# A written-out order for attention's operations in a hybrid encoder layer

**Trace summary.** How to read it: one execution, slowest core, us unless ns; L and a number is a source line. 1 busy time by engine, 2 the same in 40 slices (tenths; PEclk the granted TensorE clock), 3 DMA queues, 4 the chain that set the end, 5 groups by cost and what they waited for, 6 DMA issues and landing times.

```text
span 361.9 us, 5903 instructions; the slowest of 8 cores (351.0 to 361.9 us)
## 1 busy us (share of the span) xinstructions
PE 339.6 (94%) x2182; PEld 314.8 (87%) x2182; DVE 251.5 (69%) x458; ACT 221.1 (61%) x424; POOL 28.6 (8%) x35
## 2 busy tenths in 40 slices
PE   7799998999999967997899989999999999999995
PEld 6587886788898946877899989999999999999995
DVE  2694566978784558484248879888888888676752
ACT  3891675997776464485147777666666666545430
POOL 3000000101012707000200000000000000000000
PEclk9899999999999995599579999999999999999999
DMA  7975612434514321413825558777777777676700
GB/s 181 320 246 171 197 60 82 161 105 161 185 45 128 103 75 50 123 55 136 272 58 168 163 172 288 256 223 227 221 221 222 234 219 228 205 258 203 209 22 22
DMA packets 21067, 60.40 MB, mean 167 GB/s; under 512 B 2368, under 2 KB 4928, under 8 KB 21040
## 3 DMA queue, kind: packets, MB, share of 16 engines
q1 hardware_dynamic: 21040, 60.04, 53.3%
HBM read 59.22 MB, written 0.81 MB: 166 GB/s over the span
## 4 chain that ended last, share of the span: by engine, by line
PE 77%; ACT 8%; DVE 7%; DMA 4%; issue 3%; SPq 0%; ACTq 0%; DVEq 0%
PE bank L1457 29%; PE bank L1458 13%; PE bank L379 7%; PE bank L381 7%; PE bank L380 7%; PE bank L1297 3%; DMA x_raw<-x_win 2%; PE bank L1367 2%; PE bank L1311 2%; PE bank L1279 2%; DMA w_raw<-panels 1%; ACT probs L681 1%; ACT w_hi L613 1%; DVE probs L973 1%; PE bank L1374 1%
## 5 line engine op out<-in xcount | busy, mean ns | idle before, releaser
L928 DVE TENSOR_TENSOR w_lo<-w_raw,w_hi 128x1024 fp32r<-128x1024 f32 (+1 forms) x88 | 107.8, 1227 | 28.9 <-ACT w_hi L613 28.0
L613 ACT ACTIVATE w_hi<-w_raw 128x1024 fp32r<-128x1024 f32 (+1 forms) x89 | 93.0, 1047 | 25.9 <-PE bank L1458 19.9
L1457 PE MATMUL bank<-x_hl,w_hi 128*128 128x396 f32 x352 | 103.6, 365 | 1.2 <-DVE w_lo L928 1.2
L1458 PE MATMUL bank<-x_hl,w_lo 128*128 128x198 f32 x352 | 89.6, 254 | 0.0
L1457 PEld LDWEIGHTS bank<-x_hl,w_hi 128*128 128x128 f32 x352 | 66.2, 188 | 1.5 <-DVE w_lo L928 1.5
L1458 PEld LDWEIGHTS bank<-x_hl,w_lo 128*128 128x128 f32 x352 | 67.4, 191 | 0.0
L1457 PE MATMUL bank<-hidden_hl,w_hi 128*128 128x396 f32 x176 | 51.5, 363 | 0.0
L1458 PE MATMUL bank<-hidden_hl,w_lo 128*128 128x198 f32 x176 | 44.7, 254 | 0.0
L379 PE MATMUL bank<-xh,w_hi 128*128 128x198 f32 (+3 forms) x128 | 42.6, 333 | 1.3 <-DVE root L891 0.8
L381 PE MATMUL bank<-xh,w_lo 128*128 128x198 f32 (+3 forms) x128 | 40.1, 313 | 0.0
L380 PE MATMUL bank<-xl,w_hi 128*128 128x198 f32 (+3 forms) x128 | 40.1, 313 | 0.0
(11 more groups left out here) (132 smaller groups left out, 564.7 us busy)
## 6 DMA issues: line engine op xcount, KB each, us to landing
w_raw<-panels SPq DMA_DIRECT2D x91, 512.0 KB, 4.6
x_raw<-x_win SPq DMA_DIRECT2D x7, 416.0 KB, 10.7
bias<-table_a SPq DMA_DIRECT2D x8, 200.0 KB
bias<-table_b SPq DMA_DIRECT2D x8, 200.0 KB
bias<-table_a SPq DMA_DIRECT2D x8, 196.0 KB
bias<-table_b SPq DMA_DIRECT2D x8, 196.0 KB
x_res<-x_win SPq DMA_DIRECT2D x1, 792.0 KB, 7.5
y_out<-y_sb SPq DMA_DIRECT2D x8, 99.0 KB, 2.9
```

The source lines that it names most:

```text
L613: act.activation(hi_lo(p)[0][:, cols], raw(p)[:, cols], ACT.Copy).then_inc(w_hi_done, 1)
L928: dve.tensor_tensor(lo[:, cols], raw(p)[:, cols], f32(hi[:, cols]), ALU.subtract).then_inc(w_lo_dve, 1)
L1457: pe.matmul(out, w[0], hl.rearrange("p a q -> p (a q)"), start=start, stop=False, skip_group_check=True)
L1458: return pe.matmul(out[:, 0:NQ], w[1], hl[:, 0, :], start=False, stop=stop, skip_group_check=True)
```

**Timings so far.**

- median of 3 runs: 363.23 us (361.61 to 364.2)
- profiled execution: its time: 364.05 us
- span of its slowest core (4); of its fastest (3): 361.9 us; 351.0 us
- busy on core 4: TensorE, VectorE, ScalarE, GpSimd: 339.6, 251.5, 221.1, 28.6 us
- chain that ended last: TensorE, ScalarE, VectorE, DMA: 77%, 8%, 7%, 4%

**Computes.**

```python
h = _rmsnorm(x, norm1_g)
qa, ka, va, qb, kb, vb = jnp.split(h @ w_in, SPLITS, axis=-1)      # D_MODEL 1024
# qa, ka, qb and kb: _rmsnorm of each head, with gains qn_a_g, kn_a_g, qn_b_g, kn_b_g
oa = _neighbourhood_attn(qa, ka, va, rpb_a)       # group A: 8 heads of 64, window of 8 x 16 + meta keys
ob = _windowed_gqa(qb, kb, vb, t5_table, sink_b)  # group B: 8 heads, 2 key heads, +-128 keys, sink
mix = jnp.concatenate([_rmsnorm(oa, outn_a_g), _rmsnorm(ob, outn_b_g)], axis=-1)
x = x + mix @ w_out
h = _rmsnorm(x, norm2_g)
x = x + (jax.nn.silu(h @ w_gate) * (h @ w_up)) @ w_down            # D_FF 2816
```

**Change tried.** The loops over `n` on ScalarE, VectorE and TensorE are replaced by a written-out list of calls on each. The operations are the same; `step_piece(s, at, k0, k1)` now takes any run of the eight row blocks of a projection, `group_high` takes one chunk, and `vb_low` waits for two and then three of `vb_high` where it waited for three and then two. The loads' order on SyncE and GpSimd's work stay as they are. Parts of the lists:

```diff
             def vb_low(t):
-                dve.wait_ge(v_hi, CHUNKS + (3 if t < 3 else B_CHUNKS))
+                dve.wait_ge(v_hi, CHUNKS + (2 if t < 2 else B_CHUNKS))
...
 @blk.scalar
-            for n in range(UNITS + 4):
-                if n >= 5 and n % 2 == 1:
-                    out_half((n - 5) // 2)
-                if n < UNITS:
-                    exponent(n)
-                for t in vb_chunks(n):
-                    vb_high(t)
...
-                if n == UNITS:
-                    weight_hi(OUT0 + W_RING)
             group_square(1, 0)
...
+            exponent(15)
+            step_square(12)
+            probs_high(14)
+            probs_high(15)
+            vb_high(0)
+            vb_high(1)
+            exponent(16)
+            vb_high(2)
+            out_half(5)
+            vb_high(3)
+            vb_high(4)
+            exponent(17)
+            exponent(18)
+            probs_high(16)
+            step_square(13)
...
+            exponent(31)
+            out_half(13)
+            probs_high(30)
+            probs_high(31)
+            out_half(14)
+            group_high(2)
+            weight_hi(OUT0 + 3)
+            out_half(15)
+            weight_hi(OUT0 + 4)
+            weight_hi(OUT0 + 5)
             group_square(1, 0)
...
 @blk.vector
+            highest(18)
+            vb_low(0)
+            vb_low(1)
+            vb_low(2)
+            out_sum(5)
+            vb_low(3)
+            vb_low(4)
+            highest(19)
+            probs_low(16)
...
+            highest(30)
+            highest(31)
+            probs_low(28)
+            probs_low(29)
+            group_inverse(1)
+            out_sum(13)
+            group_scale(2)
+            probs_low(30)
+            probs_low(31)
...
 @blk.tensor
-            for n in range(UNITS):
-                if n + 2 < UNITS:
-                    scores(n + 2)
...
-                loop_piece(2 * n + 1)
-                turn(n)
-                loop_piece(2 * n + 2)
...
-                if n >= UNITS - OUT_EARLY:
-                    out_group_a(n - UNITS + OUT_EARLY, FREE_CHUNKS, False)
-                if n >= 3 and n % 2 == 1:
-                    values((n - 3) // 2)
...
+            scores(17)
+            turn(15)
+            step_means(12)
+            step_piece(13, 0, 0, 1)
+            scores(18)
+            step_piece(13, 0, 1, 6)
+            scores(19)
+            turn(16)
+            step_piece(13, 0, 6, 8)
+            values(6)
+            turn(17)
+            scores(20)
+            step_means(13)
+            values(7)
...
+            turn(28)
+            out_group_a(0, FREE_CHUNKS, False)
+            scores(31)
+            turn(29)
+            values(13)
+            out_group_a(1, FREE_CHUNKS, False)
+            turn(30)
+            turn(31)
+            values(14)
+            group_turn(1)
             out_group_a(0, SCORE_CHUNKS, True)
-            group_turn(1)
-            values(2 * HEADS - 1)
+            values(15)
             out_group_a(1, SCORE_CHUNKS, True)
```

More of the change, by code:

```diff
@@ L336, in encoder_slice @@
         FFN0 = OUT0 + len(OUT)
+        STEP0 = len(V_PANELS)
         def slot(p, ring, long):
@@ L708, in _, with va_high @@
             act.activation(rs_wide[:, :], rs_wide[:, :], ACT.Exp, scale=-0.5).then_inc(rs_done, 1)
[L709 to L713, removed]
+            def va_high(t):
+                if t == 0:
+                    act.wait_ge(rs_kept, 1)
+                    act.wait_ge(cleared, 1)
                 src, dst, rs = va_parts(t)
                 value_high(dst[:, :, 0:HD], src, rs).then_inc(v_hi, 1)
[L716 to L724, removed]
             def probs_high(n):
@@ new lines, in group_high @@
+            def group_high(c):
+                act.wait_ge(mix_scaled, c + 1)
+                act.activation(mixh[:, c, :], mix_of(c), ACT.Copy).then_inc(mix_hi, 1)
+            weight_hi(STEP0 + 2)
+            weight_hi(STEP0 + 3)
+            va_high(0)
+            va_high(1)
+            step_square(0)
+            va_high(2)
+            va_high(3)
+            weight_hi(STEP0 + 4)
+            step_square(1)
+            step_root(0)
+            step_high(0)
+            step_root(1)
@@ new lines, in _ @@
+            step_square(2)
+            step_high(1)
+            weight_hi(STEP0 + 5)
+            step_square(3)
+            step_root(2)
+            weight_hi(STEP0 + 6)
+            step_high(2)
+            step_root(3)
+            exponent(0)
+            step_high(3)
+            step_square(4)
+            exponent(1)
+            probs_high(0)
+            exponent(2)
+            weight_hi(STEP0 + 7)
+            step_square(5)
+            exponent(3)
+            probs_high(1)
+            step_root(4)
@@ new lines, in _ @@
+            weight_hi(STEP0 + 8)
+            step_high(4)
+            step_square(6)
+            step_root(5)
+            probs_high(2)
+            probs_high(3)
+            exponent(4)
+            step_root(6)
+            exponent(5)
+            step_high(5)
+            weight_hi(STEP0 + 9)
+            step_square(7)
+            weight_hi(STEP0 + 10)
+            exponent(6)
+            probs_high(4)
+            step_root(7)
+            out_half(0)
+            step_square(8)
+            step_high(6)
@@ new lines, in _ @@
+            exponent(7)
+            step_high(7)
+            probs_high(5)
+            step_root(8)
+            step_square(9)
+            out_half(1)
+            probs_high(6)
+            weight_hi(STEP0 + 11)
+            step_square(10)
+            weight_hi(STEP0 + 12)
+            step_root(9)
+            exponent(8)
+            out_half(2)
+            step_root(10)
+            exponent(9)
+            probs_high(7)
+            probs_high(8)
+            step_high(8)
+            step_high(9)
@@ new lines, in _ @@
+            exponent(10)
+            step_square(11)
+            probs_high(9)
+            step_high(10)
+            weight_hi(STEP0 + 13)
+            probs_high(10)
+            exponent(11)
+            out_half(3)
+            step_root(11)
+            probs_high(11)
+            exponent(12)
+            exponent(13)
+            probs_high(12)
+            exponent(14)
+            out_half(4)
+            probs_high(13)
+            exponent(15)
+            step_square(12)
+            probs_high(14)
@@ new lines, in _ @@
+            probs_high(15)
[10 more added lines that the diff above has]
+            step_square(13)
+            out_half(6)
+            probs_high(17)
+            exponent(19)
+            out_half(7)
+            exponent(20)
+            probs_high(18)
+            probs_high(19)
+            exponent(21)
@@ new lines, in _ @@
+            exponent(22)
+            out_half(8)
+            step_root(13)
+            probs_high(20)
+            probs_high(21)
+            exponent(23)
+            group_square(0, 0)
+            probs_high(22)
+            probs_high(23)
+            group_square(0, 1)
+            out_half(9)
+            exponent(24)
+            exponent(25)
+            step_high(13)
+            exponent(26)
+            out_half(10)
+            probs_high(24)
+            group_root(0)
+            probs_high(25)
@@ new lines, in _ @@
+            exponent(27)
+            out_half(11)
+            probs_high(26)
+            exponent(28)
+            group_high(0)
+            probs_high(27)
+            out_half(12)
+            group_high(1)
+            exponent(29)
+            probs_high(28)
+            probs_high(29)
+            exponent(30)
+            exponent(31)
[5 more added lines that the diff above has]
+            weight_hi(OUT0 + 3)
@@ L794, in _ @@
+            out_half(15)
+            weight_hi(OUT0 + 4)
+            weight_hi(OUT0 + 5)
             group_square(1, 0)
             group_square(1, 1)
-            weight_hi(OUT0 + W_LONG)
+            group_high(3)
             group_root(1)
[L798 to L801, removed]
+            weight_hi(OUT0 + 6)
+            group_high(4)
+            group_high(5)
+            group_high(6)
@@ L803, in _ @@
+            group_high(7)
+            weight_hi(OUT0 + 7)
             for b in range(4):
@@ L957, in _ @@
                               ALU.mult, ALU.add).then_inc(ms_done, 1)
-            weight_lo(5)
-            weight_lo(6)
+            weight_lo(STEP0 + 1)
             dve.wait_ge(rs_turned, 1)
@@ L963, in _, with va_low @@
             dve.wait_ge(rs_kept, 1)
-            for t in range(CHUNKS):
+            def va_low(t):
                 dve.wait_ge(v_hi, t + 1)
@@ L1031, in group_low @@
                 dve.tensor_tensor(mixl[:, c, :], mix_of(c), f32(mixh[:, c, :]), ALU.subtract).then_inc(mix_lo, 1)
[L1033 to L1073, removed]
@@ new lines, in _ @@
+            dve.wait_ge(gains_ready, 1)
+            weight_lo(STEP0 + 2)
+            va_low(0)
+            va_low(1)
+            weight_lo(STEP0 + 3)
```

(286 more changed lines are left out.)

65 lines of the change are left out of this document (2 added, 63 removed).

**After the run.** The edit saved 5.6% of the run time.

The kernel takes 342.06 us (median of 4 runs, 341.51 to 357.53), the kernel before beside it 362.74 us (361.61 to 364.2): a ratio of 0.9435, with a 95% interval of 0.9394 to 0.9475. The spans of the eight cores, which lay between 351.0 and 361.9 us, now lie between 336.3 and 339.6 us.

What follows compares the result with a forecast made beforehand. TensorE was taken to bound about 45 to 190 us, except where it waits for attention's softmax chain. Gains of together 9.5 us, less 0.5 us for new waits, gave 363.2 - 9 = 354.2 us, range 346 to 361.5.

Steps and rivals of the forecast that it cites:

- Step 1: 124 to 145 us, waits for low halves behind vb's split: 2 us of idle time and 2 us of clock back.
- Step 2: Full-speed work lost at lowered clock, 4.8 us (124 to 145) and 6.8 us (165 to 190): 2 and 3.5 us back.
- Step 3: Up to 124 us TensorE is nearly full, so only 0.5 us is gained.
- Step 4: 165 to 190 us, waits for a weight panel and probabilities: 1.5 us of idle time and 3.5 us of clock back.
- Step 5: New waits made by the change, 0.5 us taken off the gains.
- the strongest way to no gain: Waits only move and TensorE drops its clock elsewhere, so 364 us; chance of a time within 1%: 0.15.

**Why the prediction was wrong, and what was right in it.**

**The main cause** is the order of the three engines' operations within the eight units with which group B begins. These units went from 30.1 to 17.4 us on every core, 12.7 of the 25.6 us that core 4 gained. With the new order from there on alone, and the old one in group A, they took 17.2 us and the kernel 348.55 us; with the new order in group A alone they took 30.4 us. In the old order VectorE stood 10.2 us before half outputs and halves of vb that ScalarE was late with, TensorE waited 5.1 us for low halves and a row maximum from VectorE, and its clock fell to 1.2 GHz. In the new order TensorE waits 0.7 us there. VectorE's waits alone are not the cause: new lists on ScalarE and VectorE took them away and left the kernel at 0.996 of before, with 13.3 us of VectorE waiting for scores. TensorE's list has to go with them; whether it would do alone wasn't tried, but its later values alone, in the kernel before, brought nothing.

**Step 1, the first stretch, was mis-sized.** The prediction gave 124 to 145 us a gain of 2 us of idle time and 2 us of clock. The eight units that it lies in gained 12.7 us, less 1.5 us on core 4 (up to 3.4 us on others) given back in units 24 to 31. The step had TensorE's own waits (5.6 us idle, 4.8 us of clock) as what could be had and took under half of it, as though half the waits would stay. But the engines there worked 24.4, 17.3 and 14.7 of 30 us (TensorE, VectorE, ScalarE), part of TensorE's at half speed: none was near its limit, and the new order does the same in 17 us, with 16.3, 16.3 and 14.0 us of work. That could be read from the trace before: eight units in 30 us against sixteen in 64 us, where nearly all the projections are done besides. The sum also had no term for 145 to 165 us, where core 4's clock was still down:

```profile
145.00:165.00 20.00, 18.79 (x125) 15.77 (x124) 13.92 (x39) 14.40 (x38) 0.00 (x0) 0.82 0.28 80
```

**Step 2, the clock, was right in kind, but it does not have one price.** The prediction counted the work lost at half clock as if it were time, and gave back 2 us of it in the first stretch and 3.5 us at the end. That the first fall follows TensorE's waits is shown: with idle products in the gaps core 7 kept 2.4 GHz. The eight units then took 26.4 us, 3.7 us less, where 17.1 us at half clock are 8.5 us of lost work: a chain that passes through several engines is little shortened by a faster TensorE. The remaining 9.0 us of the 12.7 are there at a clock of 1.00. At the end the price was nearly full. From unit 24 to the first gate product, core 3, which kept its clock, and core 4, which had 15.1 us at half clock (13.7 us of the second fall and the rest of the first), read in the kernel before:

```profile
148.52:190.43 41.91, 39.66 (x335) 36.90 (x334) 28.60 (x69) 28.27 (x64) 2.38 (x1) 1.00 0.47 166
150.82:201.30 50.48, 46.60 (x338) 43.68 (x337) 28.92 (x69) 28.50 (x64) 2.34 (x1) 0.85 0.45 140
```

Core 4 took 8.6 us more. For 6.9 us of them TensorE was busy, nearly the 7.5 us that 15.1 us at half clock lose; the rest is idle time.

**Step 3, "nearly full" up to 124 us, was wrong.** The prediction gave group A 0.5 us, since TensorE looked busy there. Group A took 64.0 us before and takes 58.7 us now, and the new order of that part alone gave the same 58.7 us. From 45 to 105 us core 4 before read:

```profile
45.00:105.00 60.00, 57.40 (x363) 48.64 (x362) 45.28 (x91) 46.60 (x101) 6.71 (x14) 1.00 0.36 120
```

and after:

```profile
45.00:105.00 60.00, 60.00 (x400) 53.40 (x399) 46.73 (x95) 47.70 (x103) 5.38 (x14) 1.00 0.41 133
```

Busy time rose by 5%, products by 10%: products are drawn from issue to a modelled end, so short gaps between them vanish in the busy time. The count of products in the stretch shows them.

**Step 4, the end, came to the size forecast, but only on some cores and partly by another way.** Forecast were 5 us; core 4 gained 6.2 us from unit 24 to the first gate product, core 3 lost 4.6 us. With the old order at the end alone the kernel took 344.32 us instead of 342.06 us, so the new end is worth 1 to 3 us of it. The rest was the fall of the clock for 13.7 us, and it went even with the old end: it came on core 4, where ScalarE waited 3.1 us for the panel and TensorE 2.2 us behind it, and not on core 3, where the two were 1.2 and 0.4 us. Why that wait became shorter once the eight units ran faster wasn't tried. That the sum of the step came near core 4's gain is in part luck.

**Step 5, new waits, was too small.** 0.5 us were set down. In the new kernel core 4's TensorE waits 2.5 us in one piece for the first low half of the mix, ahead of the output tiles that were moved between the last units:

```profile
PE bank L380 <- DVE mixl L1127: 2.5, 1, 2.5
PE bank L1537 <- DVE mix_first L1097: 0.7, 1, 0.7
PE bank L1517 <- DVE ptl L1091: 0.2, 1, 0.2
```

These are all its waits between 45 and 180 us. The wait of 2.5 us stands on every core. Core 3, which had kept its clock from unit 24 on, now has 6.8 us at half clock there and 15 products more, and this goes with its loss of 4.6 us. So waits did move, but few: the strongest way to no gain, that they only move, did not come true. The clock was at half for 13.7 to 17.1 us on every core in the first stretch before, and is now for 3.4 or 6.8 us in all from the first unit to the first gate product.

**What to carry to other kernels.**

- Where several in-order engines pass small units round in a circle, compare milestones (the time for so many units) with the busy time of the fullest engine over them. Where that is far below the stretch, as 17.3 us of VectorE and 24.4 us of TensorE at a clock of 0.74 in 30 us, most of the difference may be had by order alone.
- Look for the engine that stands before a late operand with ready work behind it, but reorder all the engines of the circle together: two of three lists gained nothing here.
- Price a fall of the clock where it stands before counting on it, by filling the gaps or by a core that kept its clock: 17.1 us at half clock were worth 3.7 us where the engines waited for one another, and 15.1 us were worth 6.9 us where TensorE was nearly full. Count products, not busy time, to see whether it is full.

**What the hardware showed.**

**Waits of some 2 us can bring TensorE's clock down, core by core.** The same program on the same chip kept 2.4 GHz on core 3 and fell to 1.2 GHz for 13.7 us on core 4, with waits of 0.4 and 2.2 us at the same instruction. How long the fall lasts does not follow from that wait alone: with 2.4 us there core 2 had only 3.4 us at half clock. The page "TensorE: Matmul & The Clock Gate" of the Trainium skill, section "HAM oscillation — how this bites in real kernels", says that work after a gap restarts at the lower clock. The traces agree: idle products in the gaps took the half clock from 13.7 to 17.1 us down to 6.8 us or less on every core.

**VectorE and GpSimd block one another, but not in every instruction.** VectorE's two subtractions of 64 x 198, both inputs in SBUF, took 3.25 us beside GpSimd's copy and subtraction of 128 x 1024 in SBUF, and 0.73 us where GpSimd had been put off. Beside the next such subtraction of GpSimd VectorE's low half of the probabilities, which reads one input from PSUM, took its usual time. The two lines of the kernel before, core 4, timeline:

```profile
140.45 0.57 DVE L995 TENSOR_TENSOR ptl<-bank,pth 128x400 fp32r<-128x400 f32 x1
140.47 2.37 POOL L555 TENSOR_TENSOR w_lo<-w_raw,w_hi 128x1024 fp32r<-128x1024 f32 x1
```

The page "SBUF — State Buffer" of the Trainium skill, section "SBUF: two separate sides", describes a port pair shared by the two that one holds for a whole instruction, for VectorE's operations with two SBUF inputs against a GpSimd operation that reads SBUF. Both rows agree with it, by 3.25 us against 0.73 us and by an unchanged 0.57 us.
